# Sigmoid gates replaced by tanh of half the gate, in the gated unit and in the state-space merge

**Profile.** How to read it: one execution, slowest core, us unless ns; L and a number is a source line. 1 busy time by engine, 2 the same in 40 slices (tenths; PEclk the granted TensorE clock), 3 DMA queues, 4 the chain that set the end, 5 groups by cost and what they waited for, 6 DMA issues and landing times.

```text
span 2548.6 us, 38150 instructions; the slowest of 8 cores (2522.9 to 2548.6 us)
## 1 busy us (share of the span) xinstructions
PE 2236.6 (88%) x14408; PEld 1239.2 (49%) x14408; DVE 848.9 (33%) x1398; ACT 549.0 (22%) x978; POOL 443.8 (17%) x368
## 2 busy tenths in 40 slices
PE   4796578877777776989999999999999999999998
PEld 2354344444444444555655445644654465446543
DVE  4552754544464143333222342111111111111133
ACT  5551231112121173333111122100110011001111
POOL 5674522444440000100000000000000000000000
PEclk9897788889898888999999999999999999999999
DMA  9647222322224843974834443323432344234431
GB/s 248 199 144 158 44 60 57 81 61 49 61 65 108 170 80 54 158 128 82 216 67 84 83 83 67 67 50 67 83 69 50 69 87 71 50 72 81 70 112 83
DMA packets 55873, 235.03 MB, mean 92 GB/s; under 512 B 8320, under 2 KB 22912, under 8 KB 33536
## 3 DMA queue, kind: packets, MB, share of 16 engines
q0 software_dynamic: 23616, 153.66, 34.2%
q1 hardware_dynamic: 30928, 72.65, 8.8%
q10 hardware_dynamic: 1152, 6.29, 0.6%
HBM read 359.68 MB, written 27.59 MB: 152 GB/s over the span
## 4 chain that ended last, share of the span: by engine, by line
PE 73%; DVE 12%; DMA 7%; issue 3%; ACT 3%; SPq 1%; POOL 1%; DVEq 0%; ACTq 0%; POOLq 0%
PE ps L743 68%; DVE arena L1384 7%; DMA arena<-tab_d 2%; DVE arena L1396 2%; DMA arena<-p_wo 2%; ACT arena L1096 1%; PE ps L802 1%; SPq L398 1%; PE ps L827 1%; DMA arena<-p_w 1%; DVE arena L1540 1%; POOL arena L568 1%; ACT L1096 1%; DVE ps L1384 1%; DMA arena<-p_v 1%
## 5 line engine op out<-in xcount | busy, mean ns | idle before, releaser
L743 PE MATMUL ps<-arena 128*128 128x432 bf16 (+4 forms) x11376 | 2061.3, 343 | 100.1 <-DVE arena L1384 36.1
L743 PEld LDWEIGHTS ps<-arena 128*128 128x128 bf16 x11376 | 1109.1, 99 | 1028.0 <-issue 170.9
L1384 DVE TENSOR_TENSOR arena<-arena,ps 128x512 f32<-128x512 f32 (+4 forms) x364 | 220.4, 606 | 879.3 <-PE ps L743 776.2
L1384 DVE TENSOR_TENSOR arena<-arena 128x432 bf16<-128x432 bf16 (+12 forms) x522 | 273.4, 524 | 504.1 <-ACT arena L1096 459.8
L568 POOL TENSOR_TENSOR arena<-arena 128x1152 f32<-128x1152 f32 (+4 forms) x136 | 267.0, 1963 | 247.9 <-PE ps L802 149.1
L1096 ACT ACTIVATE arena<-ps 128x432 bf16<-128x432 f32 (+3 forms) x216 | 104.3, 492 | 786.1 <-PE ps L743 786.1
L1096 ACT ACTIVATE arena<-ps,arena 128x432 f32<-128x432 f32 (+4 forms) x240 | 131.5, 560 | 570.3 <-PE ps L743 523.4
L557 POOL DMA_DIRECT2D arena<-p_w x64 | 33.8, 529 | 985.7 <-PE ps L743 857.1
L1096 ACT ACTIVATE arena<-arena 128x1 f32<-128x1 f32 (+8 forms) x150 | 124.6, 856 | 208.8 <-DVE arena L1384 157.6
L1396 DVE SCALAR_TENSOR_TENSOR arena<-arena 128x2048 bf16<-128x2048 f32 (+2 forms) x45 | 103.9, 2309 | 6.5 <-PE ps L743 1.6
L1099 ACT COPY arena<-ps 128x1024 bf16<-128x1024 bf16 (+7 forms) x132 | 72.7, 584 | 146.8 <-PE ps L743 111.1
(11 more groups left out here) (78 smaller groups left out, 513.6 us busy)
## 6 DMA issues: line engine op xcount, KB each, us to landing
arena<-p_w POOLq DMA_DIRECT2D x64, 1024.0 KB, 8.2
arena<-p_gate POOLq DMA_DIRECT2D x24, 1024.0 KB, 9.8
arena<-xm SPq DMA_DIRECT2D x18, 1024.0 KB, 13.9
y<-arena SPq DMA_DIRECT2D x9, 1024.0 KB, 3.9
arena<-xp SPq DMA_DIRECT2D x8, 1024.0 KB, 9.1
arena<-ck POOLq DMA_DIRECT2D x16, 512.0 KB, 13.2
arena<-cv POOLq DMA_DIRECT2D x16, 512.0 KB, 17.6
arena<-p_wo POOLq DMA_DIRECT2D x8, 1024.0 KB, 21.2
```

The costliest lines, as they stand in the source:

```text
L743: inst = E.matmul(bank(b)[:, 0:n], lhs(kc), rhs(kc), start=kc == 0, stop=kc == KC - 1)
L1384: E.tensor_tensor(out, a, b, op).then_inc(s_dve, did('dve', *name))
```

**Old kernel.**

| | us |
|---|---|
| median of 3 runs | 2547.06 (2544.8 to 2868.92) |
| profiled execution, its own time | 2550.11 |
| its span, slowest core (core 2) | 2548.6 |
| spans of the 8 cores | 2522.9 to 2548.6 |
| TensorE busy (matmul) | 2236.6 (88%) |
| VectorE busy | 848.9 (33%) |
| ScalarE busy | 549.0 (22%) |
| of it 63 ACT_TABLE_LOAD, 1283 ns each | 80.8 |

**Task.**

```python
# state-space branch, last lines of s5_mixer
zg = jax.nn.gelu(y)
zg = zg * jax.nn.sigmoid(zg @ glu_w.astype(F32) + glu_b.astype(F32))
out = zg.astype(u.dtype) @ ssm_proj

# decoder_layer
gates = jax.nn.sigmoid((z[..., o3:] + b_gate.reshape(-1)).astype(F32)).reshape(bsz, L, N_BRANCH, D)
...
y_xa = memory_cross_attn(q, mem_k, mem_v, xa_wo)   # softmax over 256 memory tokens
merged = (gates[:, :, 0] * y_pool.astype(F32) + gates[:, :, 1] * y_ssm.astype(F32)
          + gates[:, :, 2] * y_xa.astype(F32)).astype(x.dtype)
x = x + merged @ w_out
xn2 = rmsnorm(x, norm2_g)
x = x + jnp.square(jax.nn.relu(xn2 @ mlp_w1)) @ mlp_w2
```

**Modification.** The gates of the GLU and of the state-space merge are computed as tanh(x/2) instead of sigmoid(x), with sigmoid(x) = (1 + tanh(x/2))/2. The biases of these gates are halved once, by two small VectorE operations. The addition of 1 goes into VectorE's multiplication, which becomes a scalar_tensor_tensor (`stt`). The two factors of one half, of the GLU and of the merge, are applied together as 0.25 in the addition to `merged`, which becomes a scalar_tensor_tensor too. The gates of the pooling merge and of the cross-attention merge stay sigmoids.

```diff
@@ act_program, gate() @@
-                fn(gsb[k % 2][:, 0:n], bank(bk(*src))[:, 0:n], ACT.Sigmoid, 'read', *src, bias=bias)
+                if nm in ('glu', 'ssm'):
+                    fn(gsb[k % 2][:, 0:n], bank(bk(*src))[:, 0:n], ACT.Tanh, 'read', *src, scale=0.5, bias=bias)
+                else:
+                    fn(gsb[k % 2][:, 0:n], bank(bk(*src))[:, 0:n], ACT.Sigmoid, 'read', *src, bias=bias)
@@ dve_program, sequence_states() @@
                 cp(Dhb, ssmD)
+                scaled(glub, glub, 0.5)
+                scaled(bgate[:, 16:32], bgate[:, 16:32], 0.5)
                 cp(Dhl[:, 0], Dhb)
@@ dve_program, gated_merge() @@
                             tt(merged[:, mc, t0:t0 + n], g, p, ALU.mult, 'read', 'br', nm, mc, gi)
                             C.name('dve', 'gs', nm, mc, gi)
+                        elif nm == 'ssm':
+                            stt(gtmp[:, 0:n], g, 1.0, p, ALU.add, ALU.mult, 'read', 'br', nm, mc, gi)
+                            C.name('dve', 'gs', nm, mc, gi)
+                            stt(merged[:, mc, t0:t0 + n], gtmp[:, 0:n], 0.25, merged[:, mc, t0:t0 + n], ALU.mult, ALU.add)
                         else:
                             tt(gtmp[:, 0:n], g, p, ALU.mult, 'read', 'br', nm, mc, gi)
@@ dve_program, GLU stage @@
                     E.wait_ge(s_act, at('act', 'read', 'glu', mc, gi))
-                    tt(zg2[:, mc, t0:t0 + n], gsb[k][:, 0:n], zg[:, mc, t0:t0 + n], ALU.mult, 'zg2', mc, gi)
+                    stt(zg2[:, mc, t0:t0 + n], gsb[k][:, 0:n], 1.0, zg[:, mc, t0:t0 + n], ALU.add, ALU.mult, 'zg2', mc, gi)
```

**Predicted.** The prediction took a ring of ScalarE and VectorE to pace the GLU stage and TensorE to limit the state-space merge. It summed 17 + 5 = 22 us of gain to 2525 us, range 2513 to 2541.

**After the run.** The kernel now needs 0.75% less time.

The changed kernel takes 2528.34 us in the median, the kernel before 2547.86 us in the same comparison. The ratio is 0.9925 with a 95% interval from 0.9902 to 0.9947: about 0.75% faster, under the 2% at which a change counts as faster by much. Both medians contain single executions some 12% longer, in which the chip was disturbed; the ratio leaves these out.

What follows compares the result with a forecast made beforehand.

Steps and rivals of the forecast that it cites:

- That tanh comes without a load beside exp: GLU stage and merge: tanh lies in the table exponentials use, so both loads of a GLU unit go.
- the loads staying: Rival: tanh is loaded from another table than exp, all 63 loads stay, about 2550 us; chance 12%.
- The GLU stage, predicted 17 us: GLU stage: without its two loads a unit falls from 10.54 to about 8.2 us, 2.1 x 8 = 17 us saved.
- a ring: GLU stage: ScalarE and VectorE wait on each other and set the pace, 10.54 us a unit, two 1.28 us loads inside.
- The merge, predicted 5 us: State-space merge: TensorE is the limit, about 28 loads vanish for nothing except at shared units, 5 us saved.
- about four long stalls: State-space merge, where two sequences share a unit: TensorE idles 4.14 us behind a load; each stall shortens by 1.28 us.
- More from the clock: State-space merge: perhaps more than 5 us if TensorE's clock dips less behind the shorter stalls; no size given.
- Transfers that could eat part of the gain: Transfers that aren't ready earlier could take back part of the gain; no size or chance given.
- The total: Whole kernel: 17 + 5 = 22 us saved, so 2525 us, under 1%; within 2% given 0.97.

**Why the prediction was right.**

The main cause: with tanh for sigmoid, 42 of 63 table loads of 1.283 us disappear, because ScalarE no longer changes tables between gates and exponentials. The stages that held them became shorter, the GLU stage from 89.0 to 72.8 us and the state-space merge from 213.7 to 206.9 us (medians of 8 cores). Where only the fused VectorE operations were put in, nothing changed (ratio 1.0015, interval 0.9997 to 1.0033). Where the exponentials were replaced by sigmoids and all else left alone, so that the loads disappeared without tanh, the ratio was 0.9898 (0.9872 to 0.9924), the stages 71.4 and 206.2 us.

- **That tanh comes without a load beside exp.** The prediction drew this from the Trainium skill, page "ScalarE: Activation LUTs", section "Table sets: the hidden batching unit", and gave 12% to the loads staying. The trace agrees: between 880 and 1400 us 44 loads have become 2.
- **The GLU stage, predicted 17 us, measured 16.2.** The reading was that ScalarE and VectorE release each other in a ring, with both loads of each of the 8 units in it, while TensorE has slack. An ordinary unit went from 10.54 to 8.28 us, so two loads of 1.28 us saved 2.26 us. They did not save 2.56 because behind the second one VectorE finds a copy of its own to finish (it ends at 918.22 + 0.69 = 918.91, and the product follows at 919.02). TensorE, at about 7 us of work a unit, took the new pace. With tanh in this stage alone the stage took 73.1 us. That 17 and 16.2 lie so close is in part luck. The prediction counted 2.1 us for each of 8 units, but the first unit lost no load: its gates had needed none, and its exponentials still need one. Behind the first row maxima, where the loads had stood, the stage became 14.9 us shorter (71.98 to 58.40 us from the first to the last maxima, 5.87 to 4.59 from there to the end, medians of 8 cores). The other 1.3 us lie ahead of them, where ScalarE's first gates wait for a transfer (`mv`), no load stands, and the cores differ by 2 to 3 us with either kernel.
- **The merge, predicted 5 us, measured 6.9.** This is the term whose make-up was wrong. The prediction held that TensorE is the limit in the ordinary units, so that loads vanish there for nothing, and that about four long stalls, where two sequences share a unit, lose 1.28 us each. There were three such stalls, and they did lose most of that: 4.14, 5.00 and 5.00 us became 3.19, 3.77 and 3.72, together 3.46 us. Two shorter waits, for ScalarE's copies (L1099), lost another 1.1 us (2.4 to 1.3). And ten ordinary units gained as well, where the prediction had nothing (the view of waits puts eight of their waits down to VectorE's probabilities and two to issue). One of them before, and the same unit after:

```profile
1025.14 4.54 PE L743 MATMUL ps<-arena 128*128 128x432 bf16 x24
1029.86 0.27 PE L983 MATMUL ps<-arena 128*128 128x128 bf16 x2 [0.18 <-DVE arena L1730]
...
1038.15 4.54 PE L743 MATMUL ps<-arena 128*128 128x432 bf16 x24
```

```profile
1008.08 4.54 PE L743 MATMUL ps<-arena 128*128 128x432 bf16 x24
1012.45 0.28 PE L983 MATMUL ps<-arena 128*128 128x128 bf16 x2
...
1020.74 4.54 PE L743 MATMUL ps<-arena 128*128 128x432 bf16 x24
```

In each of them two small transposes had waited 0.18 us for probabilities behind a load, and the unit took 1038.15 - 1025.14 = 13.01 us. Now the transposes come in time, under the end of the matmuls ahead of them, and the unit takes 1020.74 - 1008.08 = 12.66 us: 10 x 0.35 = 3.5 us. With tanh in the merge alone these short waits are gone on all 8 cores, with tanh in the GLU alone they all remain. The rate of 72.87 busy us of 74 left 1.13 us in that stretch unexplained; the prediction took it for nothing, and it was the trace of these waits. The three gains make about 8 us, but the core they are read from (core 2) gained only 3.4 us in the merge, 213.8 to 210.4: it lost 2.6 us to a new wait for a transfer and 2.0 us to groups of matmuls at a lower clock. Core 3, without such a wait, gained 7.0 us.
- **More from the clock.** The prediction thought that shorter stalls might keep TensorE's clock up. On six of the 8 cores they did not. On core 2 the groups of 24 matmuls right behind the three long stalls took 6.22, 6.26 and 7.08 us before and 6.93, 6.98 and 6.02 after, against 4.54 where the granted clock is 1.00, and a fourth, behind the new wait, took 6.12; the mean granted clock of the merge there is 0.95 before and 0.94 after. On cores 1 and 6 the group behind the first long stall took 4.54 us after the change, and the mean clock of the merge rose from 0.96 and 0.94 to 0.97.
- **Transfers that could eat part of the gain.** A little of this happened. In the profile after, cores 2 and 5 waited 2.6 and 1.6 us for the cached values of a sample sequence, a wait that no core had before; the merge took 210.4 and 210.1 us there, and 204.3 to 207.3 on the others. On core 1 the same matmuls waited 3.1 us, put down to VectorE; whether that too was a transfer isn't settled, and the merge took 206.6 us there.
- **The total.** The stages gained 16.2 + 6.9 = 23 us, the device time fell by 19.5 us (2547.86 to 2528.34), with an interval of the ratio that means 14 to 25 us. 2525 had been predicted. What lies between isn't settled: the part ahead of the GLU stage, in which the path only got two small operations on biases, took 860 to 897 us, differing from core to core and from run to run with every kernel, and its scatter is larger than the gap.

**What to carry to other kernels.**

Where two functions alternate on ScalarE, count the table loads and ask of each whether an engine waits behind it; writing one function through another that shares a table with its neighbour removes the pair, and the correction it needs can be free, as here, if it folds into an operation that VectorE does anyway. In a ring between two engines the loads were worth nearly all of their length, 2.26 of 2.56 us a unit; a load beside a busy TensorE may still be worth a little: here a short transpose that waited 0.2 us for its operand delayed a unit by 0.35. An engine that is busy 98.5% of a stage need not be its only limit: look up what its few waits are for.

**What the runs showed of the hardware.**

tanh was run under either table. The first gates of the GLU stage came behind the sigmoids of an earlier stage with no load (the last load before them stood at 367.55 us, ahead of those sigmoids), then one load stood ahead of the exponentials, and all later gates and exponentials of the two stages ran with that one:

```profile
885.05 1.13 ACT L1096 ACTIVATE arena<-ps,arena 128x432 f32<-128x432 f32 x2 [6.90 <-DMA mv<-arena]
886.54 0.50 ACT L1096 ACTIVATE arena<-ps,arena 128x288 f32<-128x288 f32 x1 [0.36 <-DVE arena L1399]
889.67 1.28 ACT L1096 ACT_TABLE_LOAD   x1 [2.62 <-DVE arena L1692]
890.97 0.47 ACT L1096 ACTIVATE arena<-ps,arena 128x256 f32<-128x256 f32 x1
```

The load costs 890.97 - 889.67 = 1.30 us up to the next activation, with no further gap behind it.
